# Attention front end of a two-block model: unit order, paired head norms, rotary tiles of four heads, norms of unscaled projections

## The chip, the cores and the metric

One core of a Trainium2 chip. The time is device microseconds of one execution, a single launch; the median of three runs stands for a kernel. The engines are TensorE (PE), VectorE (DVE), ScalarE (ACT), GpSimd (POOL) and the queues that issue DMAs, here SyncE's (SP) and ScalarE's.

## What is computed

Two blocks of two layers on 256 tokens of width 1024 (16 more, the meta tokens, are put in front for the first block, so T0 = 272 columns). Only the first layer's attention is touched:

```python
z = rms_norm(h, g_mix) @ w_in                      # 384 + 256 + 32 + 3*512 + 8 columns
c_q, c_kv, k_pe, fq, fk, fv, f_logit = split(z)
q  = (rms_norm(c_q, g_cq) @ w_uq).reshape(8 heads, 96)       # 64 "nope" + 32 rotary
kv = (rms_norm(c_kv, g_ckv) @ w_ukv).reshape(8 heads, 64 + 64)
k  = concat([kv[..., :64], k_pe broadcast to 8 heads])       # 96
q, k = rope_tail(rms_norm(q, g_q_mla)), rope_tail(rms_norm(k, g_k_mla))
o_mla = causal_attention(q, k, v_mla, 96 ** -0.5)
qf, kf = rms_norm(fq by head, g_q_fox), rms_norm(fk by head, g_k_fox)   # 8 heads of 64
log_f = log_sigmoid(f_logit + b_forget); F = cumsum(log_f)
o_fox = causal_attention(qf, kf, fv, 64 ** -0.5, decay F[t] - F[s])
h = h + concat([o_mla, o_fox]) @ w_out
```

rms_norm(x, g) = x * rsqrt(mean(x*x) + 1e-6) * g. Behind it come an MLP, a convolution mixer, another MLP, and a second block with a gated mixer, a recurrence and two convolution MLPs.

## The kernel before

Activations lie feature-major: 128 features on the partitions, tokens along the columns. Weights come in units of 8 blocks of 128x128 (4 KB a partition); SyncE loads two units at a time into a ring `raw`. ScalarE rounds a unit to fp32r (`whi`, L306, `split_hi`), VectorE makes the rest (`wlo`, L311, `split_lo`), three units ahead of TensorE (LA = 3), in a ring of four (HLR): the split of unit j needs unit j - 4 done. A product is three fp32r matmuls, high x high, high x low, low x high (L346 to L348; L807 to L809 and L828 to L830 in the inner units), so a unit is 24 matmuls of 272 columns. An fp32 matmul appears as two records in the trace.

All four engines run hand-written programs. Each has a loop over the 34 tiles t of the phase `attn_in` (24 units), and what an engine does at a tile is in order behind what it did at the tile before; `to(u)` makes the split of unit u + 3 first. Tiles 0 to 17 are one unit each, KN (k's nope parts) and V have four tiles in a unit, and Q has 8 tiles in three units. Tiles use PSUM banks 0 to 3 in turn (`take()`), and a bank comes free when the tile is read.

The order before is: shared tile (gate logits and k_pe), c_q (3), c_kv (2), fq (4), fk (4), fv (4), KN, V, Q. VectorE scales each tile by `rstd` (the first norm's reciprocal root) or, in KN, V and Q, by the latent's (`rs_c`), reading each half of a pair tile into its head's place (L1088). For c_q and c_kv it writes `c_raw`, multiplies the gain (L1083), ScalarE makes the high part and the square, and GpSimd the low part (L1563).

Head norms come in four groups n: fq, fk, k, q. ScalarE squares (`squares`, L1348, and L1389 for q), TensorE sums the squares head by head with fp32 matmuls of 8 columns (`head_stats`, L761), ScalarE takes the root (`roots`, L1336), VectorE the reciprocal (`inverse`, L1045), TensorE spreads one row a head to 128 rows by an fp32 matmul (`head_spread`, L774) into two banks in turn, and VectorE multiplies (`head_normed`, L1054), which frees the bank. GpSimd copies k_pe to all heads (L1569) and turns the rotary part of k and q for all eight heads at once, three operations each (L1582, L1584, L1586). v is transposed at the end of the stage (L854) and copied to `v_tok` by ScalarE (L1396). The gate's log sigmoid is on VectorE (`dve_log_sigmoid`, 8 rows), and its cumulative sum is copied into rows of q_fox and k_fox by ScalarE (L1375, L1376).

The 16 heads follow as a pipeline, fox heads first: at stage st TensorE does scores of head st (L873, L875), turns the probabilities of head st - 2 (L890) and multiplies values of head st - 3 (L907). VectorE takes the maxima (L1141, L1143), ScalarE the exponentials (L1410), VectorE the inverse sum and the product (L1148, L1153). The spread of q's inverse and its norms stand behind stage 1, and the scores of head 8 wait for GpSimd's rotary. Then comes `attn_out` (units of L346 again).

Of the kernel before, what the change touches and what calls it, by code (L numbers as in the profile page):

```python
# [18 lines left out]
F32 = mybir.dt.float32  # L19
# [5 lines left out]
P = 128  # L25
# [26 lines left out]
    ("attn_in", 24, 8, 34), ("attn_out", 8, 8, 8), ("mlp0_up", 32, 8, 32), ("mlp0_down", 32, 8, 8),  # L52
# [57 lines left out]
def param_columns():  # L110
    sizes = [("g_mix0", 8), ("g_mlp0", 8), ("g_mix1", 8), ("g_mlp1", 8), ("norm_mix0", 8), ("norm_ffn0", 8),
             ("norm_mix1", 8), ("norm_ffn1", 8), ("norm_final", 8), ("g_cq", 3), ("g_ckv", 2), ("g_q_mla", 1),
             ("g_k_mla", 1), ("g_q_fox", 1), ("g_k_fox", 1), ("b_forget", 1), ("eps", 1), ("conv_w", 24),
# [13 lines left out]
K_IDENT, K_MASK, K_ONES, K_ROPE = 0, P, 2 * P, 3 * P  # L127
K_SEL = K_ROPE + T0
NCONST = K_SEL + HEADS * HEADS
# [3 lines left out]
def program(nc, x_in, w8, w6, params_in, consts_in, rows_in, pad_in, ws_in, bs_in, out):  # L133
# [3 lines left out]
    with ctx:  # L137
# [10 lines left out]
        h = keep("h", [P, KT, T0])  # L148
        xhi = keep("xhi", [P, KT, T0], F32R)
# [12 lines left out]
        with ExitStack() as a:  # L162
# [14 lines left out]
            sel_rows = part("sel_rows", [HEADS, HEADS, P])  # L177
            fg = part("fg", [P, 5, T0])
# [19 lines left out]
        c_raw, k_pe, turned = extra[:, 0:5, :], extra[:, 5, :], extra  # L198
# [20 lines left out]
        ones = consts[:, K_ONES:K_ONES + P]  # L219

# [402 lines left out]
        def dve_log_sigmoid(dve, z, e, t1, t2, res, done, exp_asked, exp_done):  # L623
# [29 lines left out]
        QKS = [  # L653
            ("fq", q_fox, NOPE, "g_q_fox"), ("fk", k_fox, NOPE, "g_k_fox"),
            ("k", k_mla, QK, "g_k_mla"), ("q", q_mla, QK, "g_q_mla")]

        U_PE, U_CQ, U_CKV, U_FQ, U_FK, U_FV, U_KN, U_V, U_Q = 0, 1, 4, 6, 10, 14, 18, 19, 20

        TL_CQ, TL_CKV, TL_FQ, TL_FK, TL_FV, TL_KN, TL_V, TL_Q = 1, 4, 6, 10, 14, 18, 22, 26
        N_TL = 34  # L660
        tile_unit = (list(range(18)) + [U_KN] * 4 + [U_V] * 4 + [U_Q + (3 * hd + 2) // 8 for hd in range(HEADS)])
# [7 lines left out]
        c_sq, c_g, c_hi, c_lo = s("latent_square"), s("latent_gain"), s("latent_hi"), s("latent_lo")  # L669
        n_ss, n_root, n_inv, n_sp, n_out = (s("head_stat"), s("head_root"), s("head_inverse"), s("head_spread"),  # L670
                                            s("head_normed"))
        n_sq = [s(f"head_square{n}") for n in range(4)]
        rope_cos, rope_sin, rope_done, kpe_done = s("rope_cos"), s("rope_sin"), s("rope_done"), s("kpe_copied")

        def spread_bank(k):

            return (4 + k % 2) if k < 3 * HEADS else (3, 7)[k % 2]
# [57 lines left out]
        def _(pe):  # L735
# [4 lines left out]
            def take():  # L740

                if t[0] >= 4:
                    pe.wait_ge(tile_free, t[0] - 3)
                t[0] += 1
                return (t[0] - 1) % 4
# [10 lines left out]
            def head_stats(n, which=range(HEADS)):  # L756

                rows = QKS[n][2]
                for hd in which:
                    pe.wait_ge(n_sq[n], hd + 1 if n == 3 else 1)  # L760
                    mm = nc.tensor.matmul(ps[0:HEADS, 6 + n % 2, 0:T0],  # L761
                                          consts[0:rows, K_SEL + HEADS * hd:K_SEL + HEADS * (hd + 1)],
                                          wide3[0:rows, hd, :], start=hd == 0, stop=hd == HEADS - 1)
                    if hd == HEADS - 1:
                        mm.then_inc(n_ss, 1)

            def head_spread(n):

                pe.wait_ge(n_inv, n + 1)
                for hd in range(HEADS):  # L770
                    k = n * HEADS + hd
                    if k >= 2:
                        pe.wait_ge(n_out, k - 1)
# [3 lines left out]
            for u in range(0, U_FK):  # L777
                whole(u)

            pe.wait_ge(c_sq, 5)  # L780
            for i in range(5):
                mm = nc.tensor.matmul(ps[:, 4 + (i >= 3), 0:T0], ones, wide3[:, i, :], start=i in (0, 3),
                                      stop=i in (2, 4))
                if i in (2, 4):
                    mm.then_inc(c_ss, 1)
# [1032 lines left out]
```

## Time and profile before

| | |
|---|---|
| median of 3 runs | 1440.34 us (1440.21 to 1462.5) |
| profiled execution, its time | 1440.21 us |
| its span, first to last instruction | 1438.3 us |
| mean granted TensorE clock | 0.973 |
| busy, share of the span | PE 1370.4 us (95%), DVE 1003.3 (70%), ACT 738.7 (51%), POOL 457.7 (32%) |

A busy TensorE is not TensorE at its peak: matmuls are pipelined, and at the lower granted clock it is busy twice as long for the same columns. In the timeline a line merges equal instructions, and the bracket at its end gives the engine's idle time before it and what ended it.

### The profile page before, as it was taken

What the parts mean: (1) busy time and instruction counts of PE and PEld (TensorE: products, weight loads), DVE (VectorE), ACT (ScalarE), POOL (GpSimd) and SP (SyncE); (2) the same over time, 40 slices, a digit from 0 to 9 for tenths busy, and PEclk for the clock granted to TensorE, in tenths of its full rate; (3) what the DMA queues carried; (4) which work ended last, traced back from release to release, by engine and by line L of the source; (5) the groups of instructions that cost most, each with busy time, mean ns of one, the idle gap of its engine ahead of it and who ended that gap; (6) DMA issues with size and microseconds to landing.
All of it is one profiled execution on the core that took longest, in us unless ns stands there. A gap on an engine that the chain in (4) does not pass through costs nothing.

```text
span 1438.3 us, 29349 instructions
## 1 busy us (share of the span) xinstructions
PE 1370.4 (95%) x10866; PEld 1309.9 (91%) x10866; DVE 1003.3 (70%) x1498; ACT 738.7 (51%) x1212; POOL 457.7 (32%) x459
## 2 busy tenths in 40 slices
PE   5998699999999999999999999999998869999997
PEld 5965468999999999999998999999998869999996
DVE  6965666776557767655565568999559787899844
ACT  5532255544444445444355546666445765666642
POOL 3104403333111144321173632343215664333400
PEclk9977799999999999999999999999999989999998
DMA  7421002555455554555453554554464435555361
GB/s 274 147 88 59 1 1 89 177 182 198 176 179 182 194 177 176 175 206 175 175 207 117 177 199 160 198 177 166 176 221 167 150 108 184 178 196 181 139 215 56
DMA packets 34330, 230.19 MB, mean 160 GB/s; under 512 B 3820, under 2 KB 4844, under 8 KB 10484
## 3 DMA queue, kind: packets, MB, share of 16 engines
q1 hardware_dynamic: 33652, 226.46, 44.7%
q10 hardware_dynamic: 592, 2.56, 0.5%
q8 instruction: 56, 0.92, 0.3%
q14 instruction: 30, 0.25, 0.0%
HBM read 227.96 MB, written 1.05 MB: 159 GB/s over the span
## 4 chain that ended last, share of the span: by engine, by line
PE 78%; issue 7%; DVE 7%; POOL 4%; ACT 3%; DMA 0%; POOLq 0%; DVEq 0%; ACTq 0%
PE ps L346 24%; PE ps L347 24%; PE ps L348 24%; POOL xlo L436 2%; DVE wlo L311 2%; PE ps L761 1%; PE ps L774 1%; ACT whi L306 1%; POOL ssum L442 1%; DVE rstd L410 1%; DVE work L1291 1%; PE ps L954 1%; DVE work L1262 0%; DMA h<-x_fm 0%; ACT work L1536 0%
## 5 line engine op out<-in xcount | busy, mean ns | idle before, releaser
L311 DVE TENSOR_TENSOR wlo<-raw,whi 128x1024 fp32r<-128x1024 f32 (+1 forms) x448 | 553.0, 1239 | 96.4 <-ACT whi L306 95.2
L346 PE MATMUL ps<-xhi,whi 128*128 128x256 f32 (+2 forms) x2064 | 585.2, 284 | 18.5 <-DVE wlo L311 13.7
L347 PE MATMUL ps<-xlo,whi 128*128 128x256 f32 (+2 forms) x2064 | 584.1, 283 | 0.0
L348 PE MATMUL ps<-xhi,wlo 128*128 128x256 f32 (+2 forms) x2064 | 583.0, 282 | 0.0
L306 ACT ACTIVATE whi<-raw 128x1024 fp32r<-128x1024 f32 (+1 forms) x448 | 447.9, 1008 | 145.7 <-PE ps L348 142.6
L346 PEld LDWEIGHTS ps<-xhi,whi 128*128 128x128 f32 x2064 | 391.3, 190 | 22.1 <-issue 14.8
L348 PEld LDWEIGHTS ps<-xhi,wlo 128*128 128x128 f32 x2064 | 391.9, 190 | 0.0
L347 PEld LDWEIGHTS ps<-xlo,whi 128*128 128x128 f32 x2064 | 389.4, 189 | 0.3
L346 PE MATMUL ps<-hhi,whi 128*128 128x256 f32 (+1 forms) x1184 | 335.9, 284 | 8.0 <-POOL hlo L1672 7.6
L347 PE MATMUL ps<-hlo,whi 128*128 128x256 f32 (+1 forms) x1184 | 333.8, 282 | 0.0
L348 PE MATMUL ps<-hhi,wlo 128*128 128x256 f32 (+1 forms) x1184 | 333.6, 282 | 0.0
L346 PEld LDWEIGHTS ps<-hhi,whi 128*128 128x128 f32 x1184 | 224.3, 189 | 10.8 <-POOL hlo L1672 4.9
L347 PEld LDWEIGHTS ps<-hlo,whi 128*128 128x128 f32 x1184 | 224.6, 190 | 0.0
L348 PEld LDWEIGHTS ps<-hhi,wlo 128*128 128x128 f32 x1184 | 224.3, 189 | 0.0
L436 POOL TENSOR_TENSOR xlo<-xg,xhi 128x256 f32 (+4 forms) x64 | 60.9, 953 | 352.7 <-ACT xhi L427 352.5
L615 POOL TENSOR_TENSOR work<-work 128x256 f32<-128x256 f32 x48 | 65.7, 1370 | 175.3 <-ACT work L571 169.8
L460 DVE TENSOR_TENSOR h<-ps,h 128x256 f32<-128x256 f32 (+3 forms) x64 | 27.2, 425 | 122.1 <-PE ps L348 122.1
L529 POOL TENSOR_TENSOR hlo<-act,hhi 128x258 f32 (+1 forms) x64 | 66.8, 1043 | 117.7 <-ACT hhi L521 117.7
L586 ACT ACTIVATE work<-tmp,params 128x256 f32<-128x256 f32 x96 | 57.7, 601 | 87.1 <-DVE tmp L556 87.1
L427 ACT ACTIVATE xhi<-xg 128x256 fp32r<-128x256 f32 (+4 forms) x64 | 26.7, 420 | 130.0 <-DVE xg L417 130.0
L521 ACT ACTIVATE hhi<-act 128x258 fp32r<-128x258 f32 (+3 forms) x64 | 26.9, 420 | 88.4 <-DVE act L508 88.4
L442 POOL TENSOR_TENSOR ssum<-ssum,sq 128x256 f32<-128x256 f32 (+1 forms) x64 | 46.0, 719 | 58.1 <-ACT sq L423 58.1
(208 smaller groups left out, 1393.7 us busy)
## 6 DMA issues: line engine op xcount, KB each, us to landing
raw<-w SPq DMA_DIRECT2D x184, 1024.0 KB, 4.9
raw<-w SPq DMA_DIRECT2D x40, 768.0 KB, 4.1
h<-x_fm ACTq DMA_DIRECT2D x1, 1088.0 KB, 6.3
out_fm<-h SPq DMA_DIRECT2D x8, 128.0 KB, 2.0
ws<-ws_src ACTq DMA_DIRECT2D x1, 512.0 KB, 4.9
bs<-bs_rows ACTq DMA_DIRECT2D x1, 512.0 KB, 5.7
consts<-constants ACTq DMA_DIRECT2D x1, 360.0 KB, 9.5
q_fox<-decay_rows SPq DMA_DIRECT2D x1, 340.0 KB
```

The costliest lines, as they stand in the source:

```text
L306: nc.scalar.activation(whi[:, j % HLR, 0:n], raw[:, slot, col:col + n], ACT.Copy).then_inc(whi_done, 1)
L311: nc.vector.tensor_tensor(wlo[:, j % HLR, 0:n], raw[:, slot, col:col + n], whi[:, j % HLR, 0:n].bitcast(F32), ALU.subtract).then_inc(wlo_d ...
L346: nc.tensor.matmul(o, hi, xh, start=start, stop=False)
L347: nc.tensor.matmul(o, hi, xl, start=False, stop=False)
L348: mm = nc.tensor.matmul(o, lo, xh, start=False, stop=stop)
L436: nc.gpsimd.tensor_tensor(xlo[:, kt, c0:c0 + t], xg[:, slot, 0:t], xhi[:, kt, c0:c0 + t].bitcast(F32), ALU.subtract).then_inc(xlo_done, 1)
L442: nc.gpsimd.tensor_tensor(ssum[:, c0:c0 + t], ssum[:, c0:c0 + t], sq[:, slot, 0:t], ALU.add).then_inc(ssum_done, 1)
L460: nc.vector.tensor_tensor(hh, ps[:, jt % ring + (4 - ring), 0:t], hh, ALU.add).then_inc(tile_free, 1)
L521: nc.scalar.activation(hi[:, k, 0:t], src[:, j % 2, 0:t], ACT.Copy).then_inc(uhi_done, 1)
L529: nc.gpsimd.tensor_tensor(lo[:, k, 0:t], src[:, j % 2, 0:t], hi[:, k, 0:t].bitcast(F32), ALU.subtract).then_inc(ulo_done, 1)
L586: nc.scalar.activation(cb[:, j % 4, :], tmp[:, j % 2, 0:SEQ], ACT.Identity, scale=par(f"f_conv_w{layer}", it * (3 * UB) + 3 * j + 2), bias ...
L615: nc.gpsimd.tensor_tensor(half[:, i % 2, :], gg[:, i % 2, :], cb[:, (2 * i + 1) % 4, :], ALU.mult).then_inc(u_done, 1)
```

## The change

The unit order becomes shared, fq, fk, fv, c_kv, c_q, KN, V, Q. The norms of heads are taken of projections that are not scaled by the norm before them: a mean of squares needs no such scale if eps is scaled in its place, and this is what the extra statistic rows (`mean_eps`, `K_LATENT`, `K_MEAN`, `K_PE`) add. So ScalarE squares and copies fq, fk, KN and Q's nope tiles straight from PSUM (two passes a tile), without VectorE. fq and fk stay as pairs of heads in a tile; `K_PAIR` columns sum both heads of a pair with one fp32 matmul. The inverse is split into a high and a low part (`inverse_hi` on ScalarE, `inverse_lo` on VectorE), put in rows 0 to 7 and 32 to 39 of `inv`, and one fp32r matmul spreads both to a pair of heads.

```diff
+            def fox_stats(n):
+                pe.wait_ge(mean_done, 1)
+                head_stat(6 + n, ones[:, 0:HEADS], mean_eps, start=True)
+                for i in range(4):
+                    pe.wait_ge(n_sq[n], i + 1)
+                    mm = head_stat(6 + n, pair_cols(i), squares[:, 4 * n + i, :], stop=i == 3)
+                mm.then_inc(n_ss, 1)
+
+            def spread(n, i, bank):
+                pe.wait_ge(sel_done, 1)
+                pe.wait_ge(n_lo, n + 1)
+                nc.tensor.matmul(ps[:, bank, 0:T0], sel[:, i * P:(i + 1) * P], inv[:, n % 2, :], start=True,
+                                 stop=True).then_inc(n_sp, 1)
...
+            for u in range(0, U_KN):
                 whole(u)
+                if u in (5, 9):
+                    fox_stats(u // 9)
+                if u in (7, 8):
+                    for i in (0, 1):
+                        spread(0, 2 * (u - 7) + i, take_ring())
+                if u in (11, 12):
+                    for i in (0, 1):
+                        spread(1, 2 * (u - 11) + i, take_ring())
+                if u == 13:
+                    turn_v(1)
+                if u == 15:
+                    latent_stat()
```

`take_ring()` gives banks 4 and 5 in turn and waits for what used the bank two places before (fox norms, v_tok copies, k norms). Behind KN comes `q_stats_early` (4 sums), behind V `k_stats` (5), and in the eight Q tiles:

```diff
+                if x == 2:
+                    turn_v(0)
+                if x in (4, 6):
+                    for i in (0, 1):
+                        spread(2, x - 4 + i, take_ring())
+            q_stats()
+
             pe.wait_ge(vt_done, 6)
+            pe.wait_ge(k_out, 16)
...
-                if kind == "k" and hd == 0:
-                    pe.wait_ge(rope_done, 2)
+                if kind == "k":
+                    pe.wait_ge(q_out, 2 * hd + 2)
...
             for st in range(NHD + 3):
                 if st < NHD:
                     scores(st)
-                if st == 1:
-                    head_spread(3)
+                if st in (1, 2):
+                    for k in range(3 * (st - 1), 3 * st):
+                        if k >= 2:
+                            pe.wait_ge(q_copied, k - 1)
+                        spread(3, k, (3, 7)[k % 2])
```

On VectorE the norms of fq and fk read the copy and the spread and write each head; k's are done likewise with a rotary part that GpSimd has turned once for all heads (`k_rot`):

```diff
             for t in range(N_TL):
+                if t == 6:
+                    inverse(0)
+                if t == 7:
+                    inverse_lo(0)
+                if t in (8, 9):
+                    for i in (0, 1):
+                        fox_normed(0, 2 * (t - 8) + i)
+                if t == 10:
+                    inverse(1)
+                if t == 11:
+                    inverse_lo(1)
+                if t in (12, 13):
+                    for i in (0, 1):
+                        fox_normed(1, 2 * (t - 12) + i)
+                if t == 26:
+                    inverse(2)
...
+                elif TL_CKV <= t < TL_KN:
+                    nc.vector.scalar_tensor_tensor(out=clo[:, kt, :], in0=src, scalar=g,
+                                                   in1=chi[:, kt, :].bitcast(F32), op0=ALU.mult,
+                                                   op1=ALU.subtract).then_inc(c_lo, 1)
...
+                if t == 12:
+                    dve.wait_ge(fg_log, 1)
+                    nc.vector.tensor_tensor_scan(f_t2, ones[0:8, 0:1].broadcast_to([8, T0]), f_log,
+                                                 0.0, ALU.mult, ALU.add).then_inc(fg_sum, 1)
...
+                if t == 28:
+                    inverse_lo(2)
+                if t in (31, 33):
+                    for i in (0, 1):
+                        k_normed(t - 31 + i)
             to(p.units - 1)
             inverse(3)
...
-                if st == 1:
-                    head_normed(3)
+                if st == 0:
+                    inverse_lo(3)
```

At t = 1 VectorE makes the gate's argument, ScalarE its exp at t = 4 (behind that tile's two passes), VectorE at t = 5 the reciprocal and product (`fg_e`). The rest of the logarithm, 18 operations on 8 rows that each wait for the one before, is on GpSimd. ScalarE's loop does the passes, `roots(0)` at t = 6 and `inverse_hi(0)` behind tile 6, the same for group 1 at t = 10, `turned_v(1)` at 14, two DMAs that copy the gate's rows into q_fox and k_fox at 14, the latent root at 16, `roots(2)` at 26, `inverse_hi(2)` at 27, `turned_v(0)` at 29. Among the heads:

```diff
             for st in range(NHD + 3):
                 if st < NHD:
                     exps(st)
+                if st == 0:
+                    inverse_hi(3)
+                if st in (1, 2):
+                    for k in range(3 * (st - 1), 3 * st):
+                        act.wait_ge(n_sp, 12 + k + 1)
+                        act.wait_ge(k_out, 16)
+                        nc.scalar.activation(q_spread[k], ps[:, (3, 7)[k % 2], 0:T0], ACT.Copy).then_inc(q_copied, 1)
```

Q's weights are laid out so that four heads' rotary parts fill one tile and their swapped halves another; VectorE multiplies these with the cosine and the sine, GpSimd adds them. GpSimd then norms q, from SBUF copies of the spread:

```diff
+            for i in range(HEADS):
+                o, r = HALF[i % 2], slice(32 * (i % 4), 32 * (i % 4) + 32)
+                pool.wait_ge(q_copied, NSPREAD)
+                if i:
+                    pool.wait_ge(q_out, 2 * i)
+                nc.gpsimd.tensor_tensor(q_mla[0:64, i, :], q_pair[o, i // 2, :], q_spread[i // 2][o, :],
+                                        ALU.mult).then_inc(q_out, 1)
+                pool.wait_ge(q_out, 2 * i + 1)
+                nc.gpsimd.tensor_tensor(q_mla[64:96, i, :], q_rope[r, i // 4, :], q_spread[4 + i // 4][r, :],
+                                        ALU.mult).then_inc(q_out, 1)
```

The constants grow from 720 to 1000 columns (360 to 500 KB), the selection rows from 32 to 120 KB. `early` lies over xhi and xlo, `squares` over q_mla.

## Rows read from the trace of the kernel before

**Rows 1.** Busy time by stretch of core 0; the columns are named in the first line.

```profile
core 0: us, PE busy (x) PEld busy (x) DVE busy (x) ACT busy (x) POOL busy (x), PEclk, DMA share, GB/s
78.70:144.90 66.20, 59.55 (x242) 35.84 (x241) 36.54 (x55) 19.92 (x27) 15.31 (x3) 0.77 0.17 63
...
178.00:228.00 50.00, 49.86 (x302) 33.70 (x303) 30.77 (x114) 27.68 (x114) 0.00 (x0) 1.00 0.00 1
...
260.00:1438.30 1178.30, 1142.72 (x9510) 1134.16 (x9508) 829.31 (x1159) 624.27 (x955) 397.65 (x417) 0.99 0.49 174
...
88.00:92.00 4.00, 4.00 (x11) 1.06 (x8) 0.00 (x0) 0.00 (x0) 0.00 (x0) 0.50 0.71 262
```

**Rows 2.** TensorE groups by shape, 60 to 178 us: busy us, mean ns, idle before.

```profile
L774 PE MATMUL ps<-rms,sel_rows 8*128 8x272 f32 x64 | 23.9, 518 | 5.0 <-DVE q_mla L1054 1.5 <-DVE rms L1045 1.1 <-DVE k_fox L1054 1.0
...
L761 PE MATMUL ps<-wide,consts 64*8 64x272 f32 x32 | 11.2, 522 | 0.0
L761 PE MATMUL ps<-wide,consts 96*8 96x272 f32 x32 | 10.1, 451 | 1.7 <-ACT wide L1389 1.7
```

**Rows 3.** Timeline of TensorE: start us, us, instruction, count, [idle before and what ended it].

```profile
26.92 0.29 PE L346 MATMUL ps<-xhi,whi 128*128 128x272 f32 x1
...
42.06 0.29 PE L346 MATMUL ps<-xhi,whi 128*128 128x272 f32 x1
...
62.60 3.83 PE L761 MATMUL ps<-wide,consts 64*8 64x272 f32 x16
...
85.18 7.42 PE L761 MATMUL ps<-wide,consts 64*8 64x272 f32 x16
...
143.09 1.09 PE L854 MATMUL ps<-consts,v_fm 128*128 128x128 f32 x8
...
171.65 1.55 PE L890 MATMUL ps<-consts,wide 128*128 128x128 f32 x6 [8.88 <-DVE wide L1153]
```

**Rows 4.** Timeline of VectorE, splits and heads.

```profile
132.84 4.07 DVE L311 TENSOR_TENSOR wlo<-raw,whi 128x1024 fp32r<-128x1024 f32 x1 [2.75 <-ACT whi L306]
...
161.77 9.82 DVE L1153 TENSOR_SCALAR wide<-wide,soft 128x128 f32<-128x128 f32 x3
...
172.97 0.81 DVE L1153 TENSOR_SCALAR v_fm<-v_fm,soft 128x128 f32<-128x128 f32 x3
```

**Rows 5.** Timeline of GpSimd, the rotary part.

```profile
131.00 4.84 POOL L1584 TENSOR_TENSOR k_mla<-k_mla,consts 32x2176 f32<-32x2176 f32 x1
...
166.55 4.88 POOL L1586 TENSOR_TENSOR q_mla<-q_mla,extra 32x2176 f32<-32x2176 f32 x1
```

**Rows 6.** Groups by shape of ScalarE and of VectorE, 8 to 178 us.

```profile
L306 ACT ACTIVATE whi<-raw 128x1024 fp32r<-128x1024 f32 x27 | 28.1, 1049 | 17.7 <-PE ps L348 14.8 <-PE ps L830 2.8
...
L1355 ACT ACTIVATE chi<-tmp 128x272 fp32r<-128x272 f32 x5 | 2.2, 432 | 4.0 <-DVE tmp L1083 4.0
...
L1365 ACT ACT_TABLE_LOAD x1 | 1.3, 1283 | 0.0
...
L1045 DVE RECIPROCAL rms<-rms 8x272 f32<-8x272 f32 x4 | 7.3, 1836 | 1.1 <-ACT rms L1336 1.0
...
L1054 DVE SCALAR_TENSOR_TENSOR q_fox<-q_fox,params,ps 64x272 f32<-64x272 f32 x8 | 3.8, 489 | 2.8 <-PE ps L774 2.8
...
L629 DVE TENSOR_TENSOR fg<-fg 8x272 f32<-8x272 f32 x1 | 0.4, 428 | 0.0
```

**Rows 7.** Timeline of TensorE among the heads and at attn_out.

```profile
179.94 0.49 PE L873 MATMUL ps<-k_fox,q_fox 104*128 104x128 f32 x2
...
181.84 1.04 PE L890 MATMUL ps<-consts,wide 128*128 128x128 f32 x6
...
228.60 0.39 PE L346 MATMUL ps<-chi,whi 128*128 128x258 f32 x1
```

**Rows 8.** A group by shape of GpSimd.

```profile
L1563 POOL TENSOR_TENSOR clo<-tmp,chi 128x272 fp32r<-128x272 f32 x5 | 6.1, 1228 | 15.7 <-ACT chi L1355 15.7
```

**Rows 9.** DMA issues, 0 to 40 us: size and median us to landing.

```profile
consts<-constants ACTq DMA_DIRECT2D x1, 360.0 KB, 9.5
```

More of the change, by code:

```diff
@@ L148, in program @@
         h = keep("h", [P, KT, T0])
+        with ExitStack() as a:
+            early = a.enter_context(nc.sbuf_tensor("early", [P, 2 * KT, T0], F32))
         xhi = keep("xhi", [P, KT, T0], F32R)
@@ new lines, in program, with tile_ready @@
+        q_early, q_copied = s("q_stat_begun"), s("q_spread_copied")
+        raw_read, inner = s("raw_read"), s("inner_tile")
+        kpe_scaled, kpe_sq, kpe_step, k_turn = s("kpe_scaled"), s("kpe_square"), s("kpe_step"), s("kpe_turned")
+        q_cos, q_turn = s("q_cos"), s("q_turned")
+        fg_e, fg_poly, fg_log, fg_sum = s("fg_e"), s("fg_poly"), s("fg_log"), s("fg_sum")
+        def tile_ready(t):
+            if t < TL_KN:
+                return unit_done, t + 1
+            if t in (TL_KN + 3, TL_V + 3, N_TL - 1):
+                return unit_done, tile_unit[t] + 1
+            return inner, sum(1 for x in range(TL_KN, t + 1) if x not in (TL_KN + 3, TL_V + 3, N_TL - 1))
@@ new lines, in program, with tile_left @@
+        raw_tiles = ([*range(TL_FQ, TL_FV)] + [*range(TL_KN, TL_V)]
+                     + [TL_Q + x for x in range(HEADS) if Q_KIND[x] == "nope"])
+        latent_tiles = [*range(TL_CKV, TL_KN)]
+        dve_tiles = [x for x in range(N_TL) if x not in raw_tiles and x not in latent_tiles]
+        def tile_left(t):
+            if t in raw_tiles:
+                return raw_read, raw_tiles.index(t) + 1
+            if t in latent_tiles:
+                return c_lo, latent_tiles.index(t) + 1
+            return tile_free, dve_tiles.index(t) + 1
@@ L754, in whole @@
                     pe_stats(pe, 0, 0, T0)
[L756 to L773, printed above, removed]
-                    nc.tensor.matmul(ps[:, spread_bank(k), 0:T0], sel_rows[:, hd, :], rms[:, n % 2, :], start=True,
-                                     stop=True).then_inc(n_sp, 1)
-            for u in range(0, U_FK):
-                whole(u)
-            pe.wait_ge(c_sq, 5)
@@ L781, in _ @@
[L781 to L785, printed above, removed]
-            for u in range(U_FK, U_FV):
-                whole(u)
-            head_stats(0)
-            for u in range(U_FV, U_KN):
-                whole(u)
-            pe.wait_ge(c_root, 2)
-            pe.wait_ge(rows_loaded, 16)
@@ new lines, in latent_stat, with k_stats @@
+            def latent_stat():
+                pe.wait_ge(four_set, 1)
+                pe.wait_ge(n_root, 1)
+                pe.wait_ge(c_sq, 2)
+                o = ps[:, 6, 0:T0]
+                nc.tensor.matmul(o, four[:, :], mean_eps, start=True, stop=False)
+                nc.tensor.matmul(o, ones, squares[:, 0, :], start=False, stop=False)
+                nc.tensor.matmul(o, ones, squares[:, 1, :], start=False, stop=True).then_inc(c_ss, 1)
+            def k_stats():
+                pe.wait_ge(n_root, 2)
+                pe.wait_ge(kpe_sq, 2)
+                head_stat(7, consts[64:P, K_PE:K_PE + HEADS], k_square[64:P, :], start=True)
+                for i in range(4):
+                    pe.wait_ge(n_sq[2], i + 1)
+                    mm = head_stat(7, pair_cols(i), squares[:, K_SQ[i], :], stop=i == 3)
+                mm.then_inc(n_ss, 1)
@@ L1391, in _ @@
[L1391 to L1398 removed]
+                    act.wait_ge(n_lo, n - 1)
+                bias = par("eps3" if n == 3 else "eps2", rows=slice(0, HEADS)) if n != 2 else 0.0
```

530 lines of the change are left out of this document (314 added, 216 removed).

## Prediction

> **What bounds the kernel now.** I read the stretches first, then TensorE's groups and waits, then the other engines. The profiled execution spans 1438.3 us and took 1440.21 us, 1.9 us around it; the median is 1440.34, so the sum is made on the span. Behind 260 us TensorE is busy 97% of the time [rows 1] and nothing is edited (only tile counts move). All of the change lies in the 228.6 us before attn_out's first matmul. There the reader should see two halves. Until 78.7 the split matmuls run at full clock: the first matmuls of units 3 and 8 are 15.14 us apart [rows 3], so a unit of 24 takes 3.03 and a matmul 0.126. From 78.7 to 144.9 the mean granted clock is 0.77 (1 is 2.4 GHz, 0.5 is 1.2), with 6.7 us of idle time [rows 1]. Its groups say why: 32 fp32 spreads (64 records, two a matmul), as many fp32 head sums of 8 columns [rows 2], transposes, and few split matmuls between. At full clock eight head sums take 3.83 us (0.47 each); at 85.18 eight take 7.42 [rows 3], all at 0.50 as the stretch from 88 to 92 shows [rows 1]. Just before the fall TensorE did the first spreads, each waiting for VectorE to free a bank. The heads start at 144.9, and the second turn waits 8.88 us for VectorE [rows 3].
>
> That wait is not VectorE's own work. Three tensor_scalars that later take 0.81 us took 9.82 us, and ended 0.16 us behind GpSimd's last rotary operation; a wlo that otherwise takes 1.23 us took 4.07, and ended 1.07 us behind a GpSimd operation that ran as it began [rows 4, 5]. The Trainium skill (SBUF — State Buffer, "SBUF: two separate sides") has this as a rule: GpSimd and VectorE lock a port pair for a whole instruction, against VectorE operations with two SBUF inputs or in a two-port mode. Trace and rule agree (4.07 us in place of 1.23).
>
> **What it removes and adds on TensorE.** Terms at full clock, from the end of unit 1 and its statistic at 23.7 us.
> - Units 2 to 17 as before: 16 x 3.03 = 48.5.
> - Fox head sums: two lots of 5 x 0.47 = 4.7 (were two of 8).
> - Eight fp32r spreads. None is in the trace. An fp32 matmul of 272 columns costs 0.47, a split matmul of as many 0.126. I take the second, whose operands have the new one's type: 1.0; at the other end 3.8.
> - Turning v of the fox heads: 12 transposes, 1.09 us for four [rows 3], overlapped 0.25 each: 3.0. Latent sum, 3 instead of 5: 1.4.
> Sum to the end of unit 17: 82.3.
> - KN and V 6.1, early q sums (4) 1.9, k sums (5) 2.35, eight q tiles of nine matmuls 9.1, second turn 3.0, four spreads 0.5, q sums (6) 2.8: 25.7.
> So 108.0 with no wait at all. The same count for the kernel before (KN, V and q 15.2, 24 spreads and 24 sums 22.6, transposes 6, from 78.7) gives 122.5, and its heads start at 144.9: 14 us of work and 22 of gaps and half clock go, against the waits that come.
>
> **Waits that it adds.** I went through the program in order by hand, with ScalarE's split 1.05, a tile pass or root 0.43, a table 1.28, VectorE's split 1.23, a reciprocal 1.84, a norm 0.49 [rows 6].
> - The inverse of fq's sum is a five-step chain over three engines. ScalarE (one split, exp, two passes a tile) has the root at 40.1; VectorE waits for the exp, does the log's reciprocal until 40.2, a split, then the head reciprocal until 43.3; ScalarE's high part holds back its split of unit 10 to 44.8, VectorE's low part is done at 46.5. TensorE wants the spread at 44.2: 2.3 us. Norms queued behind splits on VectorE, and v's copy behind ScalarE's split, cost 1.6 more: 3.9. Unit 17 ends at 86.2.
> - ScalarE needs 0.86 a KN tile, TensorE 0.76; q's early sums give the time back, so V's banks are free. K's inverse is ready at 103, its spread comes at 105. But the split for unit 25, released by unit 21, is ahead of k's norms on VectorE; they start at 108.2, the last k spread waits until 111.9: 4.1 us with the next tile's.
> - So q's sums end at 116.0 (108.0 + 3.9 + 4.1), and the last k norms at 117.2: first scores 117.2 instead of 144.9.
> - Then q's inverse, now on the way of two heads: a split to 118.4, reciprocal 120.3, peak 121.4, three exps 122.9, high 123.4, low 123.9, two spreads 124.3; spread 2 needs a copy that stands behind the next head's exps, 127.4; scores 2 to 129.4; spread 5 needs a copy behind the exps of head 2: 132.6, or 134.4 if these scores run at half clock. I take 133.5 for the first turn (was 159.67).
> - Behind it in the old trace came 0.97 + 1.90 and then 171.65 to 228.60, with 2.33 lost at half clock until 179.94 (8.29 us for two turns, two values and one scores, which take 5.96 at the pitch of [rows 7]). At full clock 57.5. Idle between 119 and 133 will cost about as much clock as then: 2.5.
>
> **What lies beside other work.** GpSimd's rotary goes (six operations of about 4.8 us [rows 5]). For q come 16 products of 272 columns (a GpSimd operation of 272 took 1.23 [rows 8]), 20 us from about 134 on. Head 8 is due 20.8 us after the first turn and each next one 3.94 later; two products a head cost at most 2.5, so they keep ahead. They can hold up to five VectorE operations a head for at most such an operation's own time, 0.7 as I estimate it from 4.84 for eight times the columns. VectorE is busy 62% here [rows 1], and 7.9 us lie between a head's scores and its turn (two rounds of 3.94) for a chain of some 4; I take 1.0, bounds 0 and 6. The moved work of ScalarE (44 tile passes, 19 us) fits: its unit costs 1.9 of 3.03; without that cover each unit would lose what it is over. The two row copies of the gate (2.0 us each on ScalarE) become DMAs, needed 50 us later. The constants grow from 360 to 500 KB and rows from 32 to 120; they landed 9.5 us after their issue [rows 9], and the first matmul waits for VectorE's first wlo until after that. In proportion they land some 2 us later; I take 0 for the start, at most 1.
>
> **Sum.** attn_out starts at 133.5 + 57.5 + 2.5 + 1.0 = 194.5 instead of 228.6: 34 us earlier. 1440.2 - 34 = 1406 us.
>
> **Rivals.**
> - *The clock falls in the last projection stage, or the head chain is longer.* For it: in the stretch from 88 to 92, all head sums, the clock stays at 0.50 [rows 1], and the new stage has 15 such sums, 12 transposes and waits. Against: eight at 62.60 between dense units did not lower it [rows 3], and no new lot is longer. Price: 10 us of work at half, which is 10 more, and 2 in the chain: 1418.
> - *GpSimd's products hold VectorE more than its slack.* Five holds of 0.7 over four heads less the slack: 6 us, 1411; with the products late for head 8, 1415.
> - *No waits.* Everything that I found as a wait is hidden and the clock holds: 3.9 + 4.1 + 2.5 + 1.0 less, and scores full: 1394.
> - *Slower than before: the gate's logarithm on GpSimd.* VectorE's scan (t = 12) waits for 18 dependent operations started at 40.2. VectorE's queue behind it holds fk's last norms, v and every wlo; TensorE waits for v's banks from 66.2. At 1.23 us each it is done at 62.3. Up to 1.45 us an operation it costs nothing; from 3.3 us each the whole gain is gone. For it: operations of 32 rows took 4.8 us [rows 5]. Against: those had 2176 columns; 272 took 1.23 [rows 8]. GPSIMD Engine Reference of the Trainium skill (Key points) says that elementwise work is about twice as fast on VectorE: the rows agree (0.43 us for such an operation of 8 rows on VectorE [rows 6], 1.23 on GpSimd).
>
> **Numbers.** Forecast 0.60 (own range 1396 to 1411), clock or longer chain 0.17, GpSimd's holds 0.08, no waits 0.09, the gate's chain 0.06. Range: upward the clock rival with 5 us more of waits, downward the no-wait case: 1392 to 1424. About 2% (29 us, so 1411.5) is what a measurement here can tell. Faster by more: 0.60 + 0.09 and a part of the second, 0.71. Within: 0.24. Slower: 0.05, the gate's chain beyond 3.3 us.
>
> **What would show it.** Unit 17 ends near 86, first scores near 117, first turn 133, attn_out 194; granted clock 1.0 up to 117 and low near 125 to 138; spreads 0.13 us apart; no wait on VectorE of over 3 us in the heads; GpSimd's 18 small operations done before 66. Wrong if: a spread takes 0.47 (+6 us), scores wait for GpSimd's products, VectorE's scan waits, or clock 0.5 stands between 86 and 116.

## The result, and the profile after

| | before | after |
|---|---|---|
| profiled execution | 1440.21 us | 1414.17 us |
| its span | 1438.3 us | 1412.5 us |
| mean granted TensorE clock | 0.973 | 0.978 |
| median of 12 executions each, alternating | 1455.88 us | 1454.11 us |

The ratio of the times is 0.9828, with a 95% interval of 0.9775 to 0.9881: 1.7% faster. Part of the executions of either kernel are some 40 us longer, by their mean clock with the whole heads stage at a granted clock of 0.50, and the ratio leaves them out while the medians hold them. The forecast of 1406 us is missed by 8.2 us in the profiled execution, inside its range; as a forecast of the median it is missed by 48 us and lies far outside.

The stretches of the changed kernel, as in [rows 1] (front end, its end, the start of the heads, the heads, the rest):

```profile
core 0: us, PE busy (x) PEld busy (x) DVE busy (x) ACT busy (x) POOL busy (x), PEclk, DMA share, GB/s
78.70:121.27 42.57, 37.12 (x233) 29.27 (x232) 25.62 (x39) 21.43 (x43) 8.02 (x8) 0.92 0.31 103
112.00:116.00 4.00, 2.40 (x9) 1.96 (x10) 2.21 (x5) 0.00 (x0) 0.00 (x0) 0.52 0.54 225
121.27:138.01 16.74, 9.70 (x42) 6.67 (x43) 8.49 (x23) 7.19 (x25) 0.00 (x0) 0.74 0.00 0
132.00:140.00 8.00, 5.83 (x20) 3.58 (x20) 2.01 (x8) 2.71 (x10) 1.24 (x2) 0.50 0.00 1
138.01:197.65 59.64, 59.50 (x349) 40.15 (x349) 35.95 (x123) 30.78 (x126) 12.49 (x17) 0.96 0.00 1
260.00:1412.50 1152.50, 1117.65 (x9255) 1109.23 (x9253) 804.70 (x1122) 608.50 (x931) 385.02 (x405) 0.98 0.49 173
```

From 78.7 us to the first scores it now takes 42.57 us instead of 66.20, and the mean clock there is 0.92 instead of 0.77. But from 112 to 116 the clock is at its lower level, and again at the start of the heads. TensorE's timeline has the places (answering to [rows 3] and [rows 7]):

```profile
47.27 0.48 PE L831 MATMUL ps<-inv,sel 40*128 40x272 f32 x2 [1.84 <-DVE inv L1143]
...
111.88 0.39 PE L831 MATMUL ps<-inv,sel 40*128 40x272 f32 x1 [2.46 <-DVE k_mla L1166]
113.86 0.59 PE L831 MATMUL ps<-inv,sel 40*128 40x272 f32 x1 [1.60 <-DVE k_mla L1166]
...
121.27 0.46 PE L962 MATMUL ps<-k_fox,q_fox 104*128 104x128 f32 x2 [0.54 <-issue]
127.70 0.48 PE L831 MATMUL ps<-inv,sel 40*128 40x272 f32 x2 [2.58 <-DVE inv L1143]
130.47 0.59 PE L831 MATMUL ps<-inv,sel 40*128 40x272 f32 x1 [2.29 <-ACT early L1584]
137.49 0.59 PE L831 MATMUL ps<-inv,sel 40*128 40x272 f32 x1 [2.17 <-ACT early L1584]
138.01 1.55 PE L979 MATMUL ps<-consts,wide 128*128 128x128 f32 x6
...
197.65 0.39 PE L364 MATMUL ps<-chi,whi 128*128 128x258 f32 x1
```

attn_out starts at 197.65 us, 30.95 us earlier than before. Behind it the identical instructions took 1412.5 - 197.65 = 1214.85 us instead of 1438.3 - 228.6 = 1209.7; so 25.8 us of the 30.95 arrive.

### The profile page after: what moved, and what is told of

Same layout as the page of the kernel before. It is cut to its first block, busy times and chain, and to the rows that moved or that the text cites. A ratio compares the mean times of both kernels' runs of the same rounds, so it can differ in the third digit from the quotient of the medians.

```text
span 1412.5 us, 29290 instructions
## 1 busy us (share of the span) xinstructions
PE 1345.5 (95%) x10802; PEld 1300.5 (92%) x10802; DVE 972.7 (69%) x1457; ACT 740.9 (52%) x1244; POOL 462.3 (33%) x493
## 4 chain that ended last, share of the span: by engine, by line
PE 83%; DVE 7%; ACT 4%; issue 3%; POOL 2%; DMA 1%; POOLq 0%; DVEq 0%; ACTq 0%; SPq 0%
PE ps L364 25%; PE ps L366 25%; PE ps L365 25%; DVE wlo L329 2%; PE ps L962 2%; ACT whi L324 2%; PE ps L998 1%; POOL xlo L454 1%; PE ps L979 1%; PE ps L1048 1%; DMA raw<-w 1%; DVE rstd L428 1%; DVE work L1409 1%; PE ps L964 1%; PE ps L813 0%
## 5 line engine op out<-in xcount | busy, mean ns | idle before, releaser
L329 DVE TENSOR_TENSOR wlo<-raw,whi 128x1024 fp32r<-128x1024 f32 (+1 forms) x448 | 546.6, 1225 | 111.1 <-ACT whi L324 109.9
```

The source lines that it names most:

```text
L329: nc.vector.tensor_tensor(wlo[:, j % HLR, 0:n], raw[:, slot, col:col + n], whi[:, j % HLR, 0:n].bitcast(F32), ALU.subtract).then_inc(wlo_d ...
```

## Experiments

"Changed kernel" below is the kernel after, "first scores" and "first turn" are the first matmuls of L962 and L979, at 121.27 and 138.01 us. Each kernel alternated with the kernel before on one chip, but four chips were used: the first for the changed kernel once more, each of the two edits alone and the first rotary kernel; the second for the kernel before once more, both edits, the fp32 spreads and the filled waits of the changed kernel; the third for the second rotary kernel, the filled wait of the kernel before and the added wait; the fourth for the ten added matmuls. "Like for like" means with the clock taken out that one profile lost in a place where the other did not.

### The changed kernel and the kernel before once more

No edit. The changed kernel:

> The changed kernel once more, beside the one before on the same chip. Main theory: attn_out begins at about 197.7 us of the span again (197.65 in its first profile, 228.60 before), and the time behind it, in instructions that are identical, is what scatters: 1214.85 us in the first profile of the change against 1209.7 before. If that surplus of 5.15 us is chance of the clock, it comes out anywhere between 1209 and 1216 us this time. Rival: the surplus belongs to the change, since the later stages meet the clock in another phase; then it is 1214 to 1216 us again with the same stretches of 40 us at a low clock (520 to 560 us and 1080 to 1200 us behind the start of attn_out).

The kernel before:

> The kernel before once more, for its profile. Main theory: attn_out begins at 228 to 229 us again, and the time behind it, in instructions that no edit touches, scatters between 1209 and 1216 us as it does for the changed kernel (1214.85 and 1211.04 us in two profiles of it). Rival: the part behind attn_out takes 1209.7 us whenever the front end is the old one, and the surplus belongs to the change.

**Measured.** Changed kernel: ratio 0.9795 (0.9763 to 0.9827), profiled execution 1410.28 us, span 1408.6, attn_out at 197.56, so 1211.0 behind it. Before: span 1439.2, attn_out at 228.52, 1210.7 behind it. The starts repeat within 0.1 us; the part behind does not. **What follows.** Of the surplus of 5.15 us in the first profile, 3.8 (1214.85 against 1211.0) is scatter between two executions of one kernel. Two stretches of the first profile of the changed kernel, and the same ones of the first profile of before (counted from attn_out), show its kind, TensorE alone, the clock behind the busy time:

```profile
717.65:757.65 40.00, 37.34 (x302) 0.96 0.32 110
1117.65:1197.65 80.00, 68.60 (x509) 0.85 0.40 136
```

```profile
748.60:788.60 40.00, 37.34 (x316) 1.00 0.34 118
1148.60:1228.60 80.00, 68.10 (x521) 0.89 0.44 150
```

40 x 0.04 + 80 x 0.04 is 4.8 us of full clock that this execution was not granted there. In the second profile of the changed kernel the same stretches have 1.00 and 0.89, as in before. **What stays open.** Over the profiles with the heads at full clock, the five of kernels with the old front end took 1204.7 to 1210.7 us behind attn_out, and the six with the new one 1211.0 to 1215.5, with the same instructions there. The two groups do not overlap (means 1208.8 and 1212.7), so that some microseconds there go with the change is neither shown nor excluded: the rival has not fallen.

### K's norms one step earlier

```diff
-                if t in (31, 33):
+                if t in (30, 33):
                     for i in (0, 1):
-                        k_normed(t - 31 + i)
+                        k_normed((t == 33) * 2 + i)
```

> The changed kernel, with the norms of k's heads 0 and 1 taken one step of VectorE's list earlier, as soon as their sums are there. Main theory: the waits of TensorE for the k norms at 111.88 and 113.86 us (2.46 and 1.60 us) shrink to under 1.6 us together, the granted clock stays at 1.0 up to the last tile of the front end, which costs 1.1 us instead of 2.1, and the first scores begin at about 117 us instead of 121.3: attn_out 4 to 7 us earlier than 197.65. Rival (the waits are slack, or the clock falls there whether TensorE waits or not): first scores at 120 us or later and attn_out within 1 us of 197.65.

**Measured.** Ratio to before 0.9765 (0.9743 to 0.9786). Timeline of TensorE:

```profile
112.25 0.39 PE L831 MATMUL ps<-inv,sel 40*128 40x272 f32 x1 [1.14 <-DVE k_mla L1166]
...
118.44 0.46 PE L962 MATMUL ps<-k_fox,q_fox 104*128 104x128 f32 x2 [1.64 <-issue]
```

One wait of 1.14 us is left of 4.06, the clock stays at 1.00 from 100 to 124 us, and the twelve q sums take 2.92 us instead of 4.01. First scores come at 118.44; this execution had lost 1.47 us to the clock at 24 to 28 us (mean 0.59; q's early sums at 92.03 instead of 90.56), so like for like it is 117.0, 4.2 us earlier. attn_out came at 195.09, 2.5 us earlier than 197.56 and 3.9 like for like, at the edge of the 4 to 7 expected. **What follows.** The order "split first, then k's norms" cost 2.9 us of waits and 2.1 of clock behind them (the last tile and the sums); 1.1 of it comes back as a longer wait at the first scores (1.64 instead of 0.54). The theory holds for the waits and the clock.

### Q's inverse one stage earlier

```diff
-            to(p.units - 1)
             inverse(3)
...
+                if st == 1:
+                    to(p.units - 1)
...
-                if st in (1, 2):
-                    for k in range(3 * (st - 1), 3 * st):
-                        if k >= 2:
-                            pe.wait_ge(q_copied, k - 1)
-                        spread(3, k, (3, 7)[k % 2])
+                if st == 1:
+                    for k in range(4):
+                        spread(3, k, Q_BANK[k])
+                if st == 2:
+                    for k in (4, 5):
+                        pe.wait_ge(q_copied, 2 * (k - 3))
+                        spread(3, k, Q_BANK[k])
```

`Q_BANK` is 2, 3, 6, 7, 3, 7. On ScalarE `inverse_hi(3)` stands right behind `roots(3)`, no longer behind the first exponentials, and two spreads a stage are copied from stage 0 on.

> The changed kernel, with the reciprocal of q's norms put ahead of the last split on VectorE, its rounding right behind the roots on ScalarE, and the six spreads of q's pairs and their copies one stage of heads earlier. Main theory: what sets the first turn of the heads (16.7 us behind the first scores) is the chain of roots, reciprocal, spreads and copies behind the splits: the first turn begins at about 129 us instead of 138.0, and attn_out 7 to 11 us earlier than 197.65. Rival: the scores of the first stage and their exponentials set it anyway, and what is saved in front of the turn is waited for at the next one (rotary products of GpSimd at 138.7 to 152.5 us that come due): attn_out less than 3 us earlier.

**Measured.** Ratio to before 0.9724 (0.9704 to 0.9744). Timeline of TensorE:

```profile
121.23 0.46 PE L963 MATMUL ps<-k_fox,q_fox 104*128 104x128 f32 x2 [0.71 <-issue]
125.05 0.75 PE L832 MATMUL ps<-inv,sel 40*128 40x272 f32 x4
126.19 0.49 PE L963 MATMUL ps<-k_fox,q_fox 104*128 104x128 f32 x2 [0.39 <-ACT wide L1562]
128.09 0.84 PE L832 MATMUL ps<-inv,sel 40*128 40x272 f32 x2
128.86 1.05 PE L980 MATMUL ps<-consts,wide 128*128 128x128 f32 x6
```

The three waits of 7.04 us in sum are gone, the first turn comes at 128.86 instead of 137.90, and attn_out at 186.41 instead of 197.56: 9.0 us of the chain and 2.1 of the clock (the heads enter at 1.00). **What follows.** The chain, not the scores, set the first turn. Its four executions lie between 1400.04 and 1403.6 us.

### Both edits

> The changed kernel with the two edits together that were tried one at a time: the k norms of heads 0 and 1 one step of VectorE's list earlier (first scores at 118.44 us instead of 121.16), and the reciprocal, spreads and copies of q one stage earlier (attn_out at 186.41 instead of 197.56). Main theory: the two stalls lie one behind the other, so the gains add: first scores at about 118.4 us, attn_out at 183 to 184 us, and with 1211 to 1215 us behind it, spans of 1394 to 1399 us. The clock enters the heads at 1.0, so no execution has the heads at 0.50, and the median lies with the lowest times. Rival: with the scores earlier the chain of the last splits and q's roots on VectorE is met sooner, and the second edit is worth less: attn_out at 186 us or later.

**Measured.** Median 1397.82 us of six (1395.63 to 1400.78), ratio to before 0.97 (0.9682 to 0.9718). First scores 118.77, first turn 126.42, attn_out 183.97. The gains add, as the theory has it (13.6 us for 2.5 and 11.15 alone; this profile too lost clock at 24 to 28 us, 1.7 us of it); this is the best version found.

### Spreads in fp32

```diff
-            sel = part("sel", [40, NSPREAD * P], F32R)
-            inv = part("inv", [40, 2, T0], F32R)
+            sel = part("sel", [40, NSPREAD * P], F32)
+            inv = part("inv", [40, 2, T0], F32)
```

> The changed kernel with the 18 spreads as fp32 matmuls in place of fp32r (selectors and reciprocals as fp32, so the low half of the reciprocal is still carried). It sets the price of the term of the forecast that took a spread as nearly free. Main theory: each spread takes about 0.47 us instead of about 0.13 at the full clock, some 6 us over 18 at most, of which the six in front of the first turn lie in waits; attn_out 2 to 5 us later than 197.6. Rival: the spreads lie in waits everywhere (k's and q's both wait for VectorE or ScalarE): attn_out within 1 us.

**Measured.** Ratio 1.0001 (0.9932 to 1.007). Two spreads that took 0.48 us at 47.27 take 1.15 (with what overlaps):

```profile
47.46 1.15 PE L831 MATMUL ps<-inv,sel 40*128 40x272 f32 x4 [1.84 <-DVE inv L1143]
...
126.27 0.46 PE L962 MATMUL ps<-k_fox,q_fox 104*128 104x128 f32 x2 [0.18 <-issue]
```

That is 0.34 us more for each. First scores come at 126.27 instead of 121.16, 5.1 us later; 1.7 of that is clock lost at 48 to 54 us (mean 0.72, where the other profile has 1.00), so like for like twelve spreads cost 3.4 us: 4.1 by their length, less 0.7 by which the waits at the k spreads and the first scores are shorter. The first turn comes at 144.37 instead of 137.90. No execution of ten was below 1429.28 us, and the profiled one ran its heads at 0.50 to the end (attn_out at 244.03), so the 2 to 5 us expected there cannot be read off. **What follows.** Most of the spreads' time does not lie in waits: the rival falls. The forecast's choice for an operation that no row showed, 0.126 and not 0.47, was right, and worth 3.4 us before the heads.

### GpSimd's rotary by head, in the kernel before

```diff
+                    for hd in range(HEADS):
+                        nc.gpsimd.tensor_tensor(turned[a, hd, :], x[b, hd, :], consts[b, K_ROPE:K_ROPE + T0], ALU.mult)
+                        nc.gpsimd.tensor_tensor(x[a, hd, :], x[a, hd, :], consts[a, K_ROPE:K_ROPE + T0], ALU.mult)
+                        nc.gpsimd.tensor_tensor(x[a, hd, :], x[a, hd, :], turned[a, hd, :], ALU.add)
```

(each waits for the one before; for q alone, in place of three operations of 2176 columns).

> The kernel before, with one edit: the rotary products that GpSimd makes for q in 3 operations of 2176 columns are made in 24 of 272 columns. Main theory (VectorE and GpSimd keep each other out for as long as one operation of the other runs): the three wide VectorE products that took 9.82 us at 161.77 us finish in 2 to 3 us, the wait of 8.88 us that TensorE had on them at 171.65 us shrinks below 2 us, and attn_out begins 6 to 10 us ahead of 228.60. Rival: the 9.82 us come from something else than the size of GpSimd's operations, or 24 operations hold VectorE as long in sum as 3 do: the wait stays above 6 us and attn_out begins within 3 us of 228.60.

And once more:

> The kernel before with the rotary products of q in 24 operations of 272 columns once more, for a profile whose heads are at full clock. The first one showed VectorE's three products at 1.81 us instead of 9.82 and no wait of TensorE on them, but its heads at a clock of 0.50. Main theory: first scores near 141.8 us again, attn_out at 219 to 221 us, 8 to 9 us ahead of 228.5. Rival: what the wait gives back is waited for at the ninth head, whose rotary part is then late: attn_out at 225 us or later.

**Measured.** Ratio 0.9924 (0.9896 to 0.9953) in the second; VectorE and TensorE in its profile, against [rows 4] and [rows 3]:

```profile
164.16 1.81 DVE L1153 TENSOR_SCALAR wide<-wide,soft 128x128 f32<-128x128 f32 x3
```

```profile
166.02 1.05 PE L890 MATMUL ps<-consts,wide 128*128 128x128 f32 x6 [0.23 <-DVE wide L1153]
```

1.81 us in place of 9.82, a wait of 0.23 in place of 8.88, and 72.7 us from first scores (147.92) to attn_out (220.66) instead of 83.7. (This execution came to its first scores 3 us late, with more clock lost ahead of them.) GpSimd operations of an eighth of the columns (0.75 us instead of 4.8) end most of the hold, though the 24 take longer from start to end than the three did (20 us against 14.6). **What follows.** The hold goes with the length of GpSimd's operations: 9.82 us spanned two of 4.8 us, and with short ones it is 1.0 us over the 0.81 that the products take alone. With the heads at full clock the hold was worth about 11 us; the changed kernel has no such rotary, so up to as much of its 31 us is this. But the medians hardly show it: 1471.65 us of 4 executions beside 1476.37 of before, and 1448.88 of 12 beside 1444.5. In the first profile TensorE waited 1.47 us for q's spreads, at 146.8 to 148.26, and did not wait again; the clock fell there and stayed down to attn_out at 257.26:

```profile
152.00:168.00 16.00, 16.00 (x54) 0.50 0.00 1
168.00:180.00 12.00, 12.00 (x44) 0.50 0.00 0
```

### What keeps the heads at half clock: filling, making and adding

Four kernels. First, idle matmuls in the waits of the changed kernel:

```diff
                     for k in range(3 * (st - 1), 3 * st):
+                        for _ in range((5, 0, 4, 0, 1, 3)[k]):
+                            nc.tensor.matmul(ps[:, 2, 0:T0], ident[:, 0:P], consts[:, 0:T0], start=True, stop=True)
```

> The changed kernel with 13 idle matmuls (identity by constants, 272 columns, fp32, into a bank that is free) in TensorE's three waits ahead of the first turn of the heads (2.58, 2.29 and 2.18 us at 124.9 to 137.4 us). They compute nothing that is read. Main theory: the clock that was granted in the heads' start (0.50 from about 131 to 141 us) is down because of these waits; with TensorE kept busy it stays at 1.0 or is back earlier, attn_out is 1 to 4 us earlier than 197.6, and, which matters more, executions whose heads stay at 0.50 become rare: the median comes out near 1410 us instead of 1454. Rival: the clock falls in front of the heads for what TensorE does there and not for its waits; then it falls all the same, attn_out is 0 to 2 us later by the added work, and the median stays near 1454.

Second, the same idea in the kernel before, 18 such matmuls ahead of the turn of head 1, where it waited 8.88 us.

> The kernel before, with 18 idle matmuls (identity by constants, 272 columns, fp32, 0.47 us each at full clock, results overwritten) in TensorE's wait of 8.88 us for VectorE ahead of the second turn of the heads. Main theory (the heads' clock hangs on the idle time in front of them, here as in the changed kernel): no execution keeps its heads at 0.50 any more, the median falls from about 1476 to about 1438 us, and attn_out begins 1 to 3 us ahead of 228.5, since the clock has not fallen at 168. Rival: it was something in the changed kernel only, or the half clock of the earlier stages matters (0.77 over 78.7 to 144.9 us): the median stays near 1476 us.

Third, the converse, in the kernel with both edits:

```diff
                 pr = prob[i % 3]
+                if i == 0:
+                    pe.wait_ge(q_out, 8)
                 pe.wait_ge(pn_done, 3 * i + 3)
```

> The kernel with both edits (median 1397.8 us, its heads at clock 1.0 in every execution), with one wait added: the first turn of the heads waits until GpSimd has made half of q's products, which leaves TensorE idle for some 9.7 us in place of none. It is the converse of filling the waits. Main theory: the clock falls in that wait and the heads start at 0.50; the lowest times are 10 to 14 us longer (1408 to 1412 us), and part or most of the executions keep 0.50 to the end of the heads, 35 to 45 us more, so the median can lie near 1450 us. Rival: a wait costs its own length: all executions at 1407 to 1409 us.

Fourth, matmuls where nothing waits: ten at the place of the second kernel, in the kernel before with the rotary by head.

> The kernel before with q's rotary products in 24 operations, where TensorE has no wait of more than 0.3 us among the heads, and in which half of the executions (medians 1471.65 and 1448.88 us, lowest 1427.48) had the heads at 0.50 all the same; now with ten dense matmuls (272 columns, fp32, results overwritten) put ahead of the second turn. There is no idle time for them to fill: they are work added, 4.7 us at full clock and 9.4 at half. It tells whether the half clock hangs on the wait itself or on the clock with which the heads' own small matmuls begin. Main theory (the heads' work, once begun at 0.50, often does not bring the clock back, and dense matmuls do): the median falls to 1432 to 1437 us though the kernel does more, and no execution is above 1450 us. Rival (only idle time counts): the median stays at 1450 to 1475 us, the lowest time becomes 1432 us.

**Measured.**

| kernel | executions | median, lowest, highest us |
|---|---|---|
| changed | 12 and 6 | 1454.11 and 1453.86, 1410.28, 1456.06 |
| changed, waits filled | 6 | 1406.63, 1405.0, 1411.78 |
| both edits | 6 | 1397.82, 1395.63, 1400.78 |
| both edits, one wait added | 7 | 1419.4, 1406.51, 1453.16 |
| before (beside the rows below) | 23 and 17 | 1444.5 and 1442.33, 1435.12, 1484.83 |
| before, wait filled | 12 | 1440.18, 1436.64, 1444.47 |
| before, rotary by head | 12 | 1448.88, 1427.48, 1476.91 |
| the same, ten matmuls added | 12 | 1434.51, 1431.19, 1437.3 |

The stretches of 349 or 350 records below are first turn to attn_out. With both edits:

```profile
126.42:183.97 57.55, 57.41 (x349) 1.00 0.01 1
```

With the wait of 9.39 us added:

```profile
128.00:132.00 4.00, 0.00 (x0) 0.91 0.01 2
132.00:136.00 4.00, 0.00 (x0) 0.50 0.00 0
```

```profile
137.33:237.00 99.67, 99.67 (x349) 0.50 0.00 1
```

Changed kernel again, with its waits and as it entered the heads:

```profile
128.00:140.00 12.00, 7.54 (x26) 0.55 0.00 1
137.90:197.56 59.66, 59.52 (x349) 0.96 0.00 1
```

With the waits filled:

```profile
128.00:140.00 12.00, 11.59 (x53) 1.00 0.01 2
138.91:196.47 57.56, 57.42 (x350) 1.00 0.00 1
```

Half clock through the heads costs 99.67 - 57.55 = 42.1 us, and as much parts the 1454 us of most executions of the changed kernel (14 of 18) from its lowest ones. None of these 14 was profiled; the profiles with the heads at 0.50 to the end are of the fp32 spreads, the added wait and the first rotary kernel. With the waits filled, none of six executions is long, and the median falls by 47 us, though attn_out came only 1.1 us earlier (first scores 3.0 us late, with clock lost ahead of them).

With one wait of 9.39 us put into a kernel whose six executions never had it long, three of seven are at 1406.5 to 1408.6 us, the wait's own length, and four at 1419 to 1453. The rival that a wait costs only its own length falls.

In the second kernel the clock was at 0.50 from 152 to 164 us and back at 165.4, 0.7 us into the fill. Its attn_out came at 228.03 us, 0.5 us earlier than before (1 to 3 expected), and with the heads at full clock the kernel is as fast as before (ratio 0.9988). The median is 4 us lower: before had 8 long executions of 23 beside it, and the fill none of 12.

Now the fourth, the stretch around the ten added matmuls:

```profile
163.95 4.85 PE L882 MATMUL ps<-consts 128*128 128x272 f32 x20
```

```profile
152.00:164.00 12.00, 12.00 (x39) 0.50 0.00 1
164.00:176.00 12.00, 12.00 (x66) 1.00 0.00 0
```

From 149.94 us on TensorE was busy without a break in front of them, and at 0.50; behind them the clock is 1.00. The kernel does more and its median is 14 us lower: without them 9 of 16 executions were long (6 of 12 and 3 of 4, on other chips), with them none of 12, where before had 5 of 17 beside it. So idle time is one way for the clock to be down when the heads begin, but not what holds it down: the heads' own matmuls can run to their end at 0.50 while TensorE counts as busy without a pause, and with idle matmuls ahead of the heads none of 30 executions in three kernels did.

**What stays open.** How the idle matmuls do it. In this profile the clock came back at 164.0 us, within 0.1 us of the start of the first of them, so the profile does not show that they lifted it; only the counts speak for them, and neither other matmuls nor a mere delay was tried in their place. Open too is why some executions come back to full clock by themselves and others don't. The kernel with k's norms earlier entered its heads low as well (0.50 from 128 to 140 us) and had none of four long.

## Why the prediction was right and wrong

| us | before | predicted | measured |
|---|---|---|---|
| end of unit 17 | | 86.2 | 87.5 |
| end of q's sums | | 116.0 | 120.7 |
| first scores | 144.9 | 117.2 | 121.27 |
| first turn | 159.67 | 133.5 | 138.01 |
| attn_out | 228.6 | 194.5 | 197.65 |
| behind attn_out | 1209.7 | 1209.7 | 1214.85 |

- **The waits** came where they were put: 1.84 us at the first spread (2.3 foreseen), 4.06 at k's spreads (4.1), v's copies 1.9 and k_fox 0.6 (1.6 foreseen, of which 1.64 came ahead of the end of unit 17). The last k spread was foreseen at 111.9 and came at 113.86.
- **The clock between** was missed. The step "and the last k norms at 117.2: first scores 117.2" took the tile and the six sums (twelve records) behind these waits at full clock. They ran at 0.50 for the most part (the sums 4.01 us instead of 2.8). That is 2.1 of the 4.7 us by which the sums ended late; 1.3 are unit 17, and 0.86 a wait for v's copy among the Q tiles. The rival that names the clock was there, with 0.17.
- **The chain to the first turn** took 16.7 us behind the first scores (16.3 foreseen), with both copies waited for as foreseen. That it could be shortened by 9 us was not looked for.
- **First turn to attn_out** took 59.64 us, of 61.0 foreseen. GpSimd's 16 products took 0.75 to 0.81 us each, not 1.23, and its holds on VectorE (1.81 us where it takes 0.81) reached TensorE not at all: the 1.0 us for them was too much, the rival on them falls.
- **The gate's logarithm** on GpSimd ran from 41.08 to 61.3 us, 0.41 to 1.92 us an operation, in front of a scan at 68.06. That is 1.12 us each in the mean (20.2 over 18); the rival that ended slower needed 3.3 and was far off. "The rows agree" with a factor of two was loosely said: 1.23 over 0.43 is 2.9; the 0.75 us of the runs over 0.43 is 1.7.
- **Behind attn_out** the sentence "Behind 260 us TensorE is busy 97% of the time and nothing is edited" was taken to mean that the time is unchanged. It varied from 1204.7 to 1215.5 us over the profiles with the heads at full clock, and by 3.8 us between two of the changed kernel. 5.15 of the 8.2 us missed lie there, 3.15 in the front; how much of the 5.15 goes with the change is open.
- **The step that failed for the median** is "At full clock 57.5. Idle between 119 and 133 will cost about as much clock as then: 2.5." It held in the profiled execution. But the 2.5 was read from one execution in which the clock came back at 180 us; in most executions of the changed kernel it doesn't (14 of 18, by their times and mean clocks of 0.945 to 0.950), and the term is about 42 us more. The clock's loss was a term of the sum, where it should have been a case with a chance: the heads are in part at 0.50 in both kernels, and [rows 1] showed the clock at 0.50 in 4 us of full busy time without showing what it can lead to. The prediction also put the fall before these 4 us down to spreads that wait: from 78 to 82 us, where it began, TensorE was busy 3.67 of 4.00 us, and its longest wait was 0.21. The three times of before (1440.21 to 1462.5) were a hint: one was 22 us longer than two that agreed within 0.2.

- **The chances.** Faster by over 2% had 0.71. The ratio's interval lies across that bound (0.9775 to 0.9881), and so does that of the second comparison (0.9763 to 0.9827): it is a gain of about 2%, smaller than the 2.4% forecast.

The rotary by head also tests the rule of the Trainium skill that the prediction read the hold by (SBUF — State Buffer, "SBUF: two separate sides": the loser waits for the whole instruction): 9.82 us against long operations, 1.81 against short ones, 0.81 alone. The runs agree with it, in that VectorE's time follows the length of the GpSimd operations that it meets.

## What to carry to other kernels

- Look at the granted clock with which a stage of small matmuls begins. If it is low, a stage of 58 us may take 100; a few dense matmuls (272 columns, back to back) that compute nothing, ahead of it, cost 5 us and took 14 us off the median here, 47 where they lay in the changed kernel's waits, and 4 in the kernel before.
- A pipeline's first turn waits for a chain over several engines: before work is made faster, ask what stands in front of that chain on each queue. Two reorderings without any new arithmetic gave 13.6 us here, nearly half as much as the whole change.
- Cut GpSimd's operations to the length that VectorE can afford to wait, even if their sum grows: it gave 11 us in the executions whose heads ran at full clock, though hardly a lower median by itself.

## What the runs showed of the hardware that was not expected

- TensorE at 0.50 for 99.67 us without a pause. The Trainium skill (TensorE: Matmul & The Clock Gate, "Part 1: The HAM clock gate") has the clock go down with idle time and up with busy time; the first half agrees (0.91 to 0.50 over the idle 9.39 us), the second does not hold in this stretch, if the busy time that the profile counts is the measure: it is whole there.
- GpSimd took 0.75 us for a product of 272 columns on 32 partitions and 0.75 on 64; its operations on 8 partitions took 0.41 to 1.92 us. The number of partitions did not set the time.
- A spread in fp32 took 0.34 us more than in fp32r, for the same 272 columns (two took 1.15 us instead of 0.48).
